# The RWKV bonus computed as eight products with r_k stationary, behind the last round, and turned

**Trace summary.** The page is one execution under the profiler, slowest core; times in us unless marked ns, Lnnn a source line. Parts: engine busy times, 40 slices in busy tenths (PEclk is TensorE's granted clock), DMA queues, the critical chain, the costliest instruction groups (busy, mean ns, idle before and its releaser), DMA issues.

```text
span 2363.4 us, 33687 instructions
## 1 busy us (share of the span) xinstructions
PE 2103.8 (89%) x13673; PEld 1698.8 (72%) x13674; DVE 841.6 (36%) x1794; ACT 934.2 (40%) x1701; POOL 901.9 (38%) x631
## 2 busy tenths in 40 slices
PE   4999889989989869996589589998997898999898
PEld 3898756678766746775577478886877667888687
DVE  2100357430027365147453643343023254334301
ACT  3332157552237354442123244443134445444312
POOL 2422057534447322241003524544433552444442
PEclk9998589999999879798588799999999899999999
DMA  4322100123320211221111223333222212333322
GB/s 121 92 66 67 32 28 2 36 59 106 89 81 1 67 45 51 73 65 28 41 31 32 80 65 96 99 98 107 98 72 72 72 37 66 95 98 98 98 98 80
DMA packets 222649, 162.10 MB, mean 69 GB/s; under 512 B 30663, under 2 KB 205327, under 8 KB 222496
## 3 DMA queue, kind: packets, MB, share of 16 engines
q1 hardware_dynamic: 220016, 151.83, 21.7%
q0 software_dynamic: 2480, 8.12, 1.2%
HBM read 154.69 MB, written 5.24 MB: 68 GB/s over the span
## 4 chain that ended last, share of the span: by engine, by line
PE 72%; DVE 9%; ACT 4%; issue 3%; POOL 1%; POOLq 1%; DMA 0%; DVEq 0%; SPq 0%; ACTq 0%; PEld 0%; PEldq 0%
PE ps L361 13%; PE ps L331 11%; PE ps L335 11%; PE ps L332 10%; PE ps L371 6%; PE ps L1272 2%; PE ps L1283 2%; PE ps L1296 2%; PE ps L2714 1%; PE ps L1045 1%; PE ps L1613 1%; PE ps L2000 1%; PE ps L2010 1%; ACT buffer L622 1%; PE ps L1633 1%
## 5 line engine op out<-in xcount | busy, mean ns | idle before, releaser
L273 POOL TENSOR_TENSOR weights_lo<-buffer,weights_hi 128x1024 fp32r<-128x1024 f32 (+1 forms) x265 | 653.9, 2469 | 1048.1 <-ACT weights_hi L262 1047.8
L262 ACT ACTIVATE weights_hi<-buffer 128x1024 fp32r<-128x1024 f32 (+1 forms) x265 | 276.3, 1045 | 337.6 <-PE ps L371 302.4
L331 PE MATMUL ps<-u_hi,weights_hi 128*128 128x512 f32 (+1 forms) x752 | 282.2, 379 | 7.2 <-DVE u_lo L649 6.8
L332 PE MATMUL ps<-u_lo,weights_hi 128*128 128x512 f32 (+1 forms) x752 | 281.5, 378 | 0.0
L1821 ACT ACTIVATE buffer<-ps,buffer 128x512 f32<-128x512 f32 x88 | 68.5, 779 | 278.3 <-PE ps L335 278.3
L335 PE MATMUL ps<-u_hi,weights_lo 128*128 128x512 f32 (+1 forms) x752 | 176.7, 378 | 0.0
L1851 DVE SCALAR_TENSOR_TENSOR buffer<-ps,buffer,buffer 128x511 f32<-128x511 f32 x88 | 66.0, 750 | 287.7 <-ACT buffer L1821 287.7
L331 PEld LDWEIGHTS ps<-u_hi,weights_hi 128*128 128x128 f32 x752 | 143.6, 191 | 33.5 <-DVE u_lo L649 7.3
L332 PEld LDWEIGHTS ps<-u_lo,weights_hi 128*128 128x128 f32 x752 | 143.8, 191 | 25.5
L335 PEld LDWEIGHTS ps<-u_hi,weights_lo 128*128 128x128 f32 x752 | 136.7, 191 | 25.8
L877 DVE RECIPROCAL buffer<-buffer 128x1 f32<-128x1 f32 x24 | 3.8, 159 | 345.6 <-ACT buffer L805 345.5
(11 more groups left out here) (391 smaller groups left out, 4333.9 us busy)
## 6 DMA issues: line engine op xcount, KB each, us to landing
buffer<-in_w_up SPq DMA_DIRECT2D x88, 512.0 KB, 3.8
buffer<-in_w_down SPq DMA_DIRECT2D x44, 512.0 KB, 3.4
buffer<-in_diff_w_in SPq DMA_DIRECT2D x32, 512.0 KB, 4.0
buffer<-in_nsa_w_in SPq DMA_DIRECT2D x28, 512.0 KB, 3.8
buffer<-in_w_rkv SPq DMA_DIRECT2D x24, 512.0 KB, 4.1
buffer<-in_nsa_w_out SPq DMA_DIRECT2D x8, 512.0 KB, 3.6
buffer<-in_diff_w_out SPq DMA_DIRECT2D x8, 512.0 KB, 3.6
buffer<-in_norm_g POOLq DMA_DIRECT2D x8, 512.0 KB, 4.4
```

What stands on the lines that cost most here:

```text
L262: self.nc.scalar.activation(self.part_hi[:, part % self.PARTS, 0:n], self.raw[:, ld % self.RAW, 0:n], ACT.Copy).then_inc(self.hi_ready, 1)
L273: self.nc.gpsimd.tensor_tensor(self.part_lo[:, part % self.PARTS, 0:n], self.raw[:, ld % self.RAW, 0:n], self.part_hi[:, part % self.PARTS ...
L331: nc.tensor.matmul(out, hi[:, k, :], rhs[0][:, k, tokens], start=(k == 0), stop=False)
L332: nc.tensor.matmul(out, hi[:, k, :], rhs[1][:, k, tokens], start=False, stop=False)
```

**Starting point.**

| What | Value |
|---|---|
| Time, median of 3 runs | 2366.68 us |
| Profiled execution: its own time | 2365.17 us |
| Profiled execution: span | 2363.4 us |
| Busy share of the span: PE, DVE, ACT, POOL | 89%, 36%, 40%, 38% |
| Bonus, TensorE (L2672), 64 records of 128x2 | 11.1 us busy |
| Bonus, VectorE (L2826), 8 evictions of 128x8 | 167 ns each |
| Bonus, GpSimd (L2865), 8 multiplications of 128x512 | 1.27 us each |
| R products of round 7 (L2735), on the chain from | 1280.15 us |
| Last eviction of y (L2839), 0.69 us, start | 1283.84 us |
| First product of the next stage (L2940), start | 1284.63 us |

**Task.**

```python
def rwkv7_time_mix(x, mu, w_rkv, ..., r_k, gn_g, gn_b, w_o):
    ...
    _, y = lax.scan(step, state0, ...)
    ...
    y = y * gn_g.astype(f32) + gn_b.astype(f32)
    bonus = jnp.sum(r_h * k_h * r_k.astype(f32), axis=-1, keepdims=True) * v_h
    y = y + bonus.reshape(B, T, D)
    return (y * g.astype(f32)).astype(x.dtype) @ w_o
```

**Patch.** The r_k columns are put into a zeroed strip so that a slice of 16 columns holds block k's two heads at columns 2k and 2k+1 and zeros elsewhere. With such a slice stationary, the product over all 512 tokens has a row for each of the 16 heads, and the eight blocks are added up in one PSUM bank. VectorE copies the 16 rows to SBUF, TensorE turns them in four transposes, and VectorE copies the result, tokens on partitions. The two new packets, "bonus" and "turn", stand at the end of the order, behind the last y. GpSimd multiplies r into k in place, once the last transposes of k (packet TA of round 7) are done; before, it waited for the second block of inverses and then for its ring of two buffers.

```diff
-        self.rk = env.take(2, T, at=env.post_g_at)
+        self.bonus_rows = env.take(T, at=env.post_g_at)
...
-        self.keep, self.head_r_k = take(KD), take(KD, 2)
+        self.keep, self.head_r_k = take(KD), take(KD * (RH + 2))
...
-        step(v.tensor_tensor(m.head_r_k, ...
+        step(v.memset(m.head_r_k, 0.0))
+        step(v.tensor_tensor(m.head_r_k.rearrange("p (k h) -> p k h", k=KD)[:, :, 0:2], ...
...
-            if n in (6, 7):
-                self.order += [("bonus", 4 * (n - 6) + k) for k in range(4)]
+        self.order += [("bonus", last), ("turn", last)]
...
             elif name == "bonus":
-                pe.wait_ge(self.rk_ready, n + 1)
+                for k in range(KD):
+                    pe.wait_ge(self.rk_ready, k + 1)
+                    mm = mmul(ps[0:RH, 0, :], m.head_r_k[:, RH * k:RH * (k + 1)], m.k[:, k, :], start=(k == 0), stop=(k == KD - 1))
+            elif name == "turn":
+                self.wait_taken(pe, "bonus", n)
                 for i in range(NT):
-                    mm = mmul(ps[:, 0, 2 * i:2 * i + 2], m.rk[:, n % 2, i * P:(i + 1) * P], m.head_r_k[:, n, :], start=True, stop=True)
+                    mm = nc.tensor.transpose(ps[:, 0, RH * i:RH * (i + 1)], m.bonus_rows[0:RH, i * P:(i + 1) * P], env.ident[0:RH, 0:RH])
...
             elif name == "bonus":
-                op = v.tensor_copy(m.bonus[:, :, 2 * n:2 * n + 2], ps[:, 0, 0:2 * NT].rearrange("p (i h) -> p i h", h=2))
+                op = v.tensor_copy(m.bonus_rows[0:RH, :], ps[0:RH, 0, :])
+            elif name == "turn":
+                op = v.tensor_copy(m.bonus, ps[:, 0, 0:NT * RH].rearrange("p (i h) -> p i h", h=RH))
...
-        pool.wait_ge(self.inv_done, 2)
+        self.wait_ready(pool, "TA", len(self.EIGHTS) - 1)
         for k in range(KD):
-            if k >= 2:
-                self.wait_ready(pool, "bonus", k - 2)
-
-            self.env.nc.gpsimd.tensor_tensor(m.rk[:, k % 2, :], m.r[:, k, :], m.k[:, k, :], ALU.mult).then_inc(self.rk_ready, 1)
+            self.env.nc.gpsimd.tensor_tensor(m.k[:, k, :], m.r[:, k, :], m.k[:, k, :], ALU.mult).then_inc(self.rk_ready, 1)
```

More of the change, by code:

```diff
@@ L2369, in vector @@
             mix(self.R, k)
-        step(v.tensor_tensor(m.head_r_k, env.const[:, C_HEADSEL:C_HEADSEL + 2].unsqueeze(1).to_broadcast([P, KD, 2]),
+        step(v.memset(m.head_r_k, 0.0))
+        step(v.tensor_tensor(m.head_r_k.rearrange("p (k h) -> p k h", k=KD)[:, :, 0:2], env.const[:, C_HEADSEL:C_HEADSEL + 2].unsqueeze(1).to_broadcast([P, KD, 2]),
                              env.vec[:, V_B + 32:V_B + 40].unsqueeze(2).to_broadcast([P, KD, 2]), ALU.mult))
@@ L2580, in __init__ @@
                     self.order.append(key)
-            if n in (6, 7):
-                self.order += [("bonus", 4 * (n - 6) + k) for k in range(4)]
+        self.order += [("bonus", last), ("turn", last)]
         engines = {"dg": "AD", "G1": "D", "G2": "D", "TA": "A", "Z": "A", "Y": "A", "OFF": "A", "SA0": "D", "SA1": "D",
-                   "U0": "A", "U1": "A", "S0": "D", "S1": "D", "R": "A", "y": "D", "bonus": "D"}
+                   "U0": "A", "U1": "A", "S0": "D", "S1": "D", "R": "A", "y": "D", "bonus": "D", "turn": "D"}
         self.at, self.num, count = {}, {}, {"A": 0, "D": 0}
```

**Effect.** About level: a run takes 0.43% less time than it did.

The changed kernel took 2355.84 us, the median of five runs (2352.07 to 2356.81), the kernel before beside it 2364.24 us (2362.41 to 2367.32). The ratio is 0.9957, with a 95% interval of 0.9942 to 0.9971: faster, by about 10 us. The ratios in this text are those of the fast runs and not quotients of the medians, which differ by 8.4 us here. The forecast was 7 us less and 2359.8 us. The profiled execution has a time of 2355.84 us and a span of 2354.1 us, 9.3 us shorter than before.

A forecast was written before the change was run, and what follows sets the result against it. TensorE's in-order queue was taken to set the end around the change: 3.7 us less by work, 3.8 us less by clock, about 0.5 us given back, so 7 us less. Predicted 2359.8 us, range 2355.5 to 2363.8 us.

The forecast's parts named there:

- The removed blocks: Two blocks of 32 small bonus products on TensorE's chain, 5.54 and 6.02 us: both go, 11.56 us less.
- 3.7 us by work alone: Around the bonus: 11.56 us of blocks removed against a new tail of 7.9 us, 3.7 us less without the clock.
- The new tail: Behind the last y: eight products, eviction, transposes, small eviction and handovers, 8.6 us; 7.9 us with the y eviction hidden.
- The clock behind the blocks: R and y products behind either block run slow, some 1.4 us too long each; full clock expected with long products.
- The head of the next stage: 16 transposes there take 3.68 us at the slow clock; about 1 us of it reaches the chain as gain.
- GpSimd beside VectorE: On the state chain, GpSimd working at the same time gives back about 0.5 us of the gain.
- GpSimd is done before the new products begin: Its eight multiplications of 1.27 us start near 1255 us and finish before the products need them.
- The sum: Whole change: 3.7 us by work and 3.8 us by clock, less about 0.5 us given back: 7 us less.

**Why it got faster, and where the forecast was off.**

The bonus was 32 pairs of weight load and product in two blocks within the last rounds; the change made eight products of 512 columns behind the last round, with two evictions and four transposes after them. The kernel went from 2364.24 to 2355.84 us, ratio 0.9957 (0.9942 to 0.9971); repeated against 20 runs of the kernel before, 0.9978 (0.9968 to 0.9988). At the change, from the last product ahead of both old blocks to the first product of the next stage, the trace shows 26.2 us before and 20.0 us after, 6.2 us less. The half clock had cost the kernel before 6.5 us there, so the gain is TensorE's clock; 0.9 us less of work and wait is all but taken back by a new gap of up to 0.9 us, and 0.35 us by GpSimd working beside VectorE.

**The main cause.** The old products moved two columns each. Their records kept TensorE busy (2.95 of 3.00 us), and still the granted clock fell from 1.00 to 0.50, from 2.4 to 1.2 GHz, in each block and stayed low over what followed. In the kernel before (from:to, us, busy PE, PEld, DVE, ACT, POOL; PEclk; DMA; GB/s), end of the first block, what follows it, then the second block in two parts:

```profile
1260.90:1263.90 3.00, 2.95 (x16) 2.93 (x16) 0.17 (x1) 0.00 (x0) 2.39 (x2) 0.62 0.00 0
1263.90:1266.50 2.60, 2.60 (x49) 2.58 (x50) 0.85 (x2) 0.00 (x0) 1.27 (x1) 0.50 0.03 6
...
1274.06:1277.00 2.94, 2.90 (x20) 2.84 (x19) 0.33 (x2) 0.59 (x1) 1.62 (x2) 0.71 0.00 0
1277.00:1280.08 3.08, 3.08 (x15) 3.06 (x16) 0.17 (x1) 0.00 (x0) 0.91 (x1) 0.50 0.02 5
```

With 32 such pairs put back into the changed kernel as idle work it took 2365.76 us; with wide products of the same time at full clock in their stead 2359.82 us; without either 2353.76 us. The ratios to the kernel before are 1.0036 (1.0022 to 1.0051), 1.0002 (0.9986 to 1.0017) and 0.9978. With only the operands exchanged at the old places, one product of 512 columns in place of four of two, the ratio was 0.9967 (0.9952 to 0.9981), all that the change brought; its trace has 4.4 of the 6.2 us, as the clock also fell once in its last round. With only the place changed, the old small products behind the last round, it was 0.9982 (0.9971 to 0.9993); its trace has 2.1 us. There the clock fell within the block all the same, but fewer products stood behind it.

The kernel has more two-column products, in an earlier stage that the change leaves alone. There 64 records in a row, behind long products without a gap, took 11.1 us and lost the clock; 16 records at a time between long products kept it, here in the trace of the kernel before:

```profile
968.00:973.00 5.00, 5.00 (x25) 5.00 (x25) 0.00 (x0) 0.00 (x0) 0.00 (x0) 0.50 0.12 44
...
981.00:982.80 1.80, 1.80 (x18) 1.80 (x17) 0.00 (x0) 1.54 (x2) 0.41 (x1) 1.00 0.00 0
```

The Trainium skill's "TensorE: Matmul & The Clock Gate" (Part 1, "What's actually happening") says that the clock follows how busy the engine has been lately, with half rate as the state of an idle one. By that rule a full queue of records should have kept the clock; the trace doesn't agree: TensorE was busy by its records for 2.95 of 3.00 us, and the clock fell.

**The removed blocks, 11.56 us, "3.7 us by work alone": right in sum, misread in kind.** The forecast took both blocks off whole, and they went. But it called them work. At the full clock 64 records of 0.125 us are 8.0 us; another 0.65 us was the wait for GpSimd, and the remaining 2.9 us were the clock, already low inside the blocks. The new tail of 7.8 us against 8.65 us of old work and wait: the change in work is worth 0.9 us, not the 3.7 us that the forecast had.

**The new tail, 7.9 us: right.** From the last y product to the head of the next stage it is 8.6 us (products 6.99, eviction 0.69, transposes 0.40, eviction 0.23, the rest handovers), less 0.8 us of y eviction and handover that now hide: 7.8.

**The clock behind the blocks, 1.4 us each: right in sum, by two misses.** The products behind the first block, SA to y (the forecast counted R and y alone), went from 5.4 to 3.5 us, 1.9 us less. R and y behind the second went from 3.7 us to 2.95, 0.7 us less, though the work in them takes 2.0, as with the idle wide products ahead of them: a gap of up to 0.9 us stands within y, in which TensorE waited for nothing that the profile shows. It came in both traces of the changed kernel (0.54 and 0.81 us idle) and stays unexplained. With the 2.9 us inside the blocks the clock cost the old kernel 6.5 us here (2.9, 1.9 and 1.7).

**The head of the next stage, "about 1 us reaches the chain": this step failed; nothing reached it.** Its 16 transposes went from 3.68 to 1.97 us, and the first reduction of that stage started 0.9 us earlier, counted from its head. At the second reduction the 0.9 us were gone. The second reduction waits for two rows (gn_g and gn_b) which GpSimd fetches only once the stage has begun. The chain of the kernel with idle two-column products shows that wait:

```profile
1283.35 5.09 DMA buffer<-in_gn_b
```

In the changed kernel L2979 issues the fetch and L2988 is GpSimd's first use of the row; L2999 is the second reduction:

```profile
1274.17 0.53 POOL L2979 DMA_DIRECT2D buffer<-in_gn_b  x1
...
1279.31 1.22 DVE L2999 TENSOR_REDUCE buffer<-buffer 128x16 f32<-128x1024 f32 x1 [0.97 <-ACT buffer L2965]
1279.42 2.36 POOL L2988 TENSOR_TENSOR buffer<-buffer 128x1024 f32<-128x1024 f32 x1 [2.79 <-DMA buffer<-in_gn_b]
```

The kernel before, the same three:

```profile
1285.47 0.53 POOL L2976 DMA_DIRECT2D buffer<-in_gn_b  x1
...
1290.59 1.22 DVE L2996 TENSOR_REDUCE buffer<-buffer 128x16 f32<-128x1024 f32 x1
1290.70 2.35 POOL L2985 TENSOR_TENSOR buffer<-buffer 128x1024 f32<-128x1024 f32 x1 [2.77 <-DMA buffer<-in_gn_b]
```

From the issue to the second reduction it is 5.1 us in both. Before, VectorE reached it just as the rows landed; after, it stood idle for 0.97 us (the profile names ScalarE, which ended in the same moment; in the second trace of the same kernel it names the fetch, at 0.94 us). Stages behind a common end start their fetches together with their products, so a faster head only waits longer. Fetching the rows earlier was not tried.

**GpSimd beside VectorE, a loss of 0.5 us: about right.** In the changed kernel its eight multiplications run from 1250.0 to 1260.3 us. The scaling of the state, which reads two operands from SBUF, took 1.28 and 0.77 us beside it instead of 0.42; the addition ahead of it, with one operand in PSUM, stayed at 0.42. On the chain that cost 0.35 us. The Trainium skill's "GPSIMD Engine Reference" (section 1, Specifications) states this: the two engines share their SBUF interfaces, and VectorE's instructions with two SBUF inputs contend. This case's trace agrees in both halves. The forecast that GpSimd is done before the new products begin held: they begin at 1264.75 us.

**The sum, 7 us, and the time: here the rest of the kernel was the step that failed.** The parts (11.56, less 7.8, plus 2.6, less 0.35) give 6.0 us and the trace 6.2 at the change; the first measurement gave 10 us, the repetition 5. The forecast held the rest of the kernel at nothing: it had no term for chance elsewhere, and took one median of three runs, 2366.68 us, as its base, where the other medians of the same kernel were 2364.24, 2360.08 and 2363.17 us. The traces show where the chance lies (all in us; mark: the end of the last OFF product, which stands ahead of both old blocks; head: the first product of the next stage; "idle" products are work that nobody waits for):

| Kernel | Start to mark | Mark to head of next stage | Mark to second reduction | Mark to end |
|---|---|---|---|---|
| before | 1258.5 | 26.2 | 32.1 | 1104.9 |
| changed | 1253.4 | 20.0 | 26.0 | 1100.7 |
| changed, again | 1250.5 | 20.2 | 26.2 | 1100.6 |
| changed, idle two-column products | 1250.3 | 32.2 | 38.1 | 1111.3 |
| changed, idle wide products | 1258.9 | 28.9 | 34.9 | 1107.2 |
| changed, no bonus | 1252.5 | 13.9 | 19.8 | 1096.1 |
| changed, old form of product | 1251.9 | 24.2 | 30.1 | 1104.5 |
| before, operands exchanged | 1249.4 | 22.1 | 27.7 | 1100.9 |

Ahead of the mark, where nothing that matters differs, the column spreads over 9.6 us; from second reduction to end it spreads over 4.0 us (1072.3 to 1076.3). The 5.1 us ahead of the change in the first pair of traces lie well inside that; 2.7 of them were there at the earlier stage's first two-column product (961.9 against 959.2 us). The time of a run goes with its mean granted clock: of the 38 later runs of the kernel before, the five at 0.912 or less took 2362.01 to 2368.96 us, the three at 0.917 took 2357.29 to 2358.03. So part of the chance is the clock again; what moves it from run to run stays open. From mark to end the change is worth 4.2 us in the traces, and its two ratios leave 7 to 14 us and 3 to 8 us. The measured time, 2355.84 us, came out at the very bottom of the forecast's range because a gain of some 4 to 7 us met luck in the rest of the kernel; how much of the first 10 us was luck can't be told closer than that.

**What to carry to other kernels.**

Look at the granted clock inside and behind a run of small products before calling its time work: here the clock cost 6.5 us, 2.9 of them inside the blocks. Exchanging the operands, so that the few columns are stationary and the many move, brought the gain even at the old places. Count a faster head of a stage only up to the first wait for something that starts with the stage. And where two traces differ ahead of the code that was changed, repeat the base before believing the total.

**What was not expected of the hardware.**

- The clock fell to 0.50 while TensorE's records filled the time: in the kernel with idle two-column products PEclk was 0.81 and 0.64 in the two blocks, 0.55 and 0.56 behind them, and 1.00 once 512-column products ran. At the first place no gap stood ahead of it.
- It also falls without them, and not each time: in the last round, whose chain leaves TensorE idle for 1.40 and 0.88 us, it was 0.52 in the kernel without a bonus and 1.00 in the changed one, whose code is the same there.
- The same program reached the same instruction at times some us apart: the changed kernel its mark at 1253.4 and 1250.5 us. Its whole runs spread from 2350.36 to 2358.99 us.
